# Attention's output turned in 32x32 blocks by VectorE and reloaded through DRAM, in one layer of a hybrid encoder

**Trace summary.** The page is one execution under the profiler, slowest core; times in us unless marked ns, Lnnn a source line. Parts: engine busy times, 40 slices in busy tenths (PEclk is TensorE's granted clock), DMA queues, the critical chain, the costliest instruction groups (busy, mean ns, idle before and its releaser), DMA issues.

```text
span 1003.9 us, 12085 instructions
## 1 busy us (share of the span) xinstructions
PE 986.0 (98%) x4614; PEld 810.5 (81%) x4614; DVE 674.6 (67%) x983; ACT 522.4 (52%) x700; POOL 150.5 (15%) x184
## 2 busy tenths in 40 slices
PE   9999999999999999999999999999999999999995
PEld 6888888888887887877877888789788888888884
DVE  6486875346656653443448457686889889888883
ACT  6744322345545553332452304544588687887783
POOL 1010001121120311121130000012012112121111
PEclk9999999999999999999999999999999999999999
DMA  9476567874361655973284345137899999999994
GB/s 348 144 221 145 134 142 234 252 224 159 135 232 61 244 195 188 348 283 140 95 314 164 105 173 224 55 128 286 345 401 403 380 404 391 392 405 380 403 404 93
DMA packets 125987, 245.27 MB, mean 244 GB/s; under 512 B 69072, under 2 KB 69376, under 8 KB 113600
## 3 DMA queue, kind: packets, MB, share of 16 engines
q1 hardware_dynamic: 105520, 172.51, 47.2%
q0 software_dynamic: 20112, 71.37, 21.6%
q10 hardware_dynamic: 288, 0.52, 0.2%
HBM read 203.07 MB, written 52.08 MB: 254 GB/s over the span
## 4 chain that ended last, share of the span: by engine, by line
PE 67%; issue 26%; DVE 3%; POOL 3%; ACT 1%; DMA 0%; POOLq 0%; SPq 0%; ACTq 0%; DVEq 0%
PE ps L481 16%; PE ps L483 16%; PE ps L482 16%; PE ps L1874 3%; PE ps L1875 3%; PE ps L1847 2%; PE ps L1909 2%; POOL x_exp L858 1%; POOL out_y L869 1%; PE ps L2017 1%; PE ps L2033 1%; PE ps L1968 1%; DVE w_lo L453 1%; PE ps L1891 1%; PE ps L2024 1%
## 5 line engine op out<-in xcount | busy, mean ns | idle before, releaser
L481 PE MATMUL ps<-w_hi,s_hi 128*128 128x512 f32 x640 | 255.6, 399 | 0.8 <-issue 0.8
L483 PE MATMUL ps<-w_lo,s_hi 128*128 128x512 f32 x640 | 249.7, 390 | 0.0
L482 PE MATMUL ps<-w_hi,s_lo 128*128 128x512 f32 x640 | 249.3, 390 | 0.0
L481 PEld LDWEIGHTS ps<-w_hi,s_hi 128*128 128x128 f32 x640 | 120.3, 188 | 26.4 <-issue 2.2
L482 PEld LDWEIGHTS ps<-w_hi,s_lo 128*128 128x128 f32 x640 | 120.3, 188 | 25.3 <-issue 1.0
L483 PEld LDWEIGHTS ps<-w_lo,s_hi 128*128 128x128 f32 x640 | 120.1, 188 | 25.4
L417 DVE TENSOR_TENSOR w_lo<-raw,w_hi 128x2048 fp32r<-128x2048 f32 x40 | 91.6, 2290 | 47.4 <-ACT w_hi L412 47.2
L1016 ACT ACTIVATE stage<-ps,x_rstd 128x512 f32<-128x512 f32 x64 | 44.0, 688 | 140.4 <-PE ps L483 140.0
L412 ACT CAST w_hi<-raw 128x2048 fp32r<-128x2048 f32 x40 | 76.2, 1910 | 16.8 <-DMA raw<-in_w_in 11.2
L453 DVE TENSOR_TENSOR lo_x<-raw_x,hi_x 128x2048 fp32r<-128x2048 f32 x32 | 72.5, 2286 | 6.9 <-ACT hi_x L430 6.9
L453 DVE TENSOR_TENSOR lo_x<-raw_x,w_hi 128x2048 fp32r<-128x2048 f32 x32 | 72.6, 2287 | 5.3 <-ACT w_hi L430 5.2
(11 more groups left out here) (308 smaller groups left out, 1830.7 us busy)
## 6 DMA issues: line engine op xcount, KB each, us to landing
raw<-in_w_in SPq DMA_DIRECT2D x30, 1024.0 KB, 8.5
raw_x<-in_w_gate SPq DMA_DIRECT2D x30, 1024.0 KB, 24.3
raw_x<-in_w_down SPq DMA_DIRECT2D x18, 1024.0 KB, 23.7
raw_x<-in_w_up SPq DMA_DIRECT2D x16, 1024.0 KB, 21.2
raw<-in_w_up SPq DMA_DIRECT2D x16, 1024.0 KB, 22.3
raw<-in_w_down SPq DMA_DIRECT2D x14, 1024.0 KB, 23.2
x_slots<-in_c_empty SPq DMA_DIRECT2D x4, 2112.0 KB, 21.1
x_exp<-x_slots POOLq DMA_DIRECT2D x16, 528.0 KB, 13.6
```

What stands on the lines that cost most here:

```text
L481: nc.tensor.matmul(out, s_h, w_h, start=first, stop=False)
L482: nc.tensor.matmul(out, s_l, w_h, start=False, stop=False)
L483: return nc.tensor.matmul(out, s_h, w_l, start=False, stop=last)
```

**Old kernel.**

| what | value |
|---|---|
| time, median of 3 runs | 1005.37 us (1004.75 to 1006.37) |
| profiled execution, its time and its span | 1005.73 us, 1003.9 us |
| busy share TensorE, weight load, VectorE, ScalarE, GpSimd | 98%, 81%, 67%, 52%, 15% |
| mean granted TensorE clock of the span | 0.996 of full speed |
| chain that ended last, by engine | TensorE 67%, issue 26%, VectorE 3%, GpSimd 3% |
| weight block of `w_in`, issue by SyncE to landing | 1024 KB, median 8.5 us |
| four slot fills `x_slots<-in_c_empty`, issue to landing | 2112 KB each, median 21.1 us; issued 362.4 to 400.9 us |
| fifth fill of `x_slots`, issued at 432.9 us | 1056 KB, 12.5 us to landing; the fill of `out_y` beside it 1024 KB, 16.6 us |
| DMA engines busy, by 10 us from 400 to 460 us | 0.95, 1.02, 0.47, 0.84, 0.97, 0.30 |
| moved in the same stretches, GB/s | 321, 401, 191, 268, 371, 120 |
| TensorE's transposes of `od` | 80 (40 of them of attention's output), median 273 ns |

**Reference program.**

```python
def diff_out(o, g_sub, lam_init, w_diff_o, dtype):
    B, H, T, _ = o.shape
    o = rmsnorm(o, g_sub) * (1.0 - lam_init)
    o = o.transpose(0, 2, 1, 3).reshape(B, T, D_V_W).astype(dtype)
    return jnp.einsum('btv,vd->btd', o, w_diff_o)

# the layer
rq, rk, rv, rg, dq, dk, dv, gr, gd = project(rmsnorm(x, g_mix), w_in, pos, g_q, g_k)   # 1024 -> 8192
m = sigmoid(gr) * retention_out(retention(rq, rk, rv), rg, g_ret, w_ret_o) \
  + sigmoid(gd) * diff_out(diff_attention(dq, dk, dv), g_sub, lam_init, w_diff_o)
x = x + m @ w_out
x = x + hier_moe(rmsnorm(x, g_ffn))     # top-1 group of 4, top-2 of its 4 experts, SwiGLU, 16 experts in all
```

**Patch.** Tiles of `od` are turned by VectorE and through DRAM.

After it has normed a tile of `od`, VectorE transposes it in 32x32 blocks into one of two buffers. SyncE stores the blocks, four stores a tile (two for the 64-row tile), each to its place in a DRAM scratch, so that the scratch holds the transposed tile, and reloads it over `od`. The stores of the first three tiles are issued after weight block 29 and before the fill that belongs to it; after block 33 follow the reloads of these three, the stores of the last two, and their reloads. ScalarE and VectorE split the source from the reloaded tile in SBUF; TensorE's 40 transposes of it and the PSUM banks they took are gone. Counters of the other transposes are moved by that number, and one gate load, whose buffer overlaps the new ones, waits for the last two stores.

```diff
+    od_turned = [at("od_turned0", [P, D_MODEL], f32, X + 98304), at("od_turned1", [P, D_MODEL], f32, X + 102400)]
...
+    od_T = scratch("od_T", TT * D_MODEL, P)
...
+        def store_od(t):
+            sp.wait_ge(od_blocks, t + 1)
+            columns = od_T[t * D_MODEL:(t + 1) * D_MODEL, :].rearrange("(j a) (q b) -> q a j b", a=BLOCK, q=STRIPS, b=BLOCK)
+            for q in range(od_strips(t)):
+                blocks = od_turned[t % 2][q * BLOCK:(q + 1) * BLOCK, :].rearrange("a (j b) -> a j b", b=BLOCK)
+                sp.dma_start(columns[q], blocks).then_inc(od_stored[t], 16)
+
+        def reload_od(t):
+            sp.wait_ge(od_stored[t], 16 * od_strips(t))
+            columns = od_T[t * D_MODEL:(t + 1) * D_MODEL, 0:P if t < PT else SAMPLE].rearrange("(k p) c -> p k c", p=P)
+            sp.dma_start(od_columns(t), columns).then_inc(x_in[t], 16)
+
         for n in range(4, N0):
             dense_load(n)
+            if n == BPC * 15 - 1:
+                for t in range(3):
+                    store_od(t)
+            if n == BPC * 16 + 1:
+                for t in range(3):
+                    reload_od(t)
+                for t in range(3, TT):
+                    store_od(t)
+                for t in range(3, TT):
+                    reload_od(t)
             if n % BPC == 1 and n // BPC - 3 in DVE_CHUNKS:
                 store_turned(n // BPC - 3)
             g = n - FILL_AT
...
         pool.wait_ge(ro_squared, UNITS)
+        for t in range(3, TT):
+            pool.wait_ge(od_stored[t], 16 * od_strips(t))
         load_gate("gr", 0, 4)
...
+        def od_hi(t):
+            rows = P if t < PT else SAMPLE
+            act.wait_ge(x_in[t], 32)
+            nc.scalar.copy(s_hi[:, :, t * P:t * P + rows], od_columns(t)).then_inc(shi_ready, 2)
...
             if r >= 16:
-                source_hi(1, r - 16)
+                od_hi(r - 16)
...
-        source_hi(1, PT)
+        od_hi(PT)
         root()
...
+        def turn_od(t):
+            rows = slice(0, P if t < PT else SAMPLE)
+            dve.wait_ge(src_ready, t + 1)
+            if t >= 2:
+                dve.wait_ge(od_stored[t - 2], 16 * od_strips(t - 2))
+            v.transpose(od_turned[t % 2][rows], od[rows, t, :]).then_inc(od_blocks, 1)
...
+            v.tensor_tensor(lo, od_columns(t), hi.bitcast(f32), ALU.subtract).then_inc(slo_ready, 2)
...
             if r in (4, 6, 8, 10, 12):
                 norm_attention((r - 4) // 2)
+                turn_od((r - 4) // 2)
...
             if r >= 16:
-                source_lo(1, r - 16)
-        source_lo(1, PT)
+                od_lo(r - 16)
+        od_lo(PT)
...
-        def attended_source(t):
-            pe.wait_ge(src_ready, t + 1)
-            source(1, t, od[:, t, :])
...
             tile_state(r)
-            if r >= 16:
-                attended_source(r - 16)
-        attended_source(PT)
```

More of the change, by code:

```diff
@@ L336, in build @@
     state_ready, state_evacuated, state_stored = sem("state_ready"), sem("state_evacuated"), sem("state_stored")
-    src_ready, src_transposed = sem("src_ready"), sem("src_transposed")
+    src_ready, src_transposed, od_blocks = sem("src_ready"), sem("src_transposed"), sem("od_blocks")
+    od_stored = [sem(f"od_stored{t}") for t in range(TT)]
     gate_in = [sem(f"gate_in{i}") for i in range(5)]
@@ L537, in first_block, with od_strips, od_columns @@
         return t[:, k0 // 4, k0 % 4 * COLS:((k1 - 1) % 4 + 1) * COLS]
+    BY_PE = source_unit(2, 0)
+    def od_strips(t):
+        return STRIPS if t < PT else SAMPLE // BLOCK
+    def od_columns(t):
+        rows = P if t < PT else SAMPLE
+        return od[:, t, :].rearrange("p (k c) -> p k c", k=KC)[:, :, 0:rows]
     def source_column(s, t, half):
@@ L834, in _ @@
         for t in range(1, TT):
-            pool.wait_ge(src_transposed, source_unit(3, t) + 2)
+            pool.wait_ge(src_transposed, source_unit(3, t) - BY_PE + 2)
             load_residual(t)
@@ L962, in source_hi @@
                 u = source_unit(s, t) + half
-                act.wait_ge(src_transposed, u + 1)
+                act.wait_ge(src_transposed, u - BY_PE + 1)
                 if len(halves) == 1 and half == 0:
@@ L1315, in source_lo, with od_lo @@
                                 hi.bitcast(f32), ALU.subtract).then_inc(slo_ready, 1)
+        def turn_od(t):
[4 more added lines that the diff above has]
+            v.transpose(od_turned[t % 2][rows], od[rows, t, :]).then_inc(od_blocks, 1)
+        def od_lo(t):
+            rows, c0 = P if t < PT else SAMPLE, t * P
+            dve.wait_ge(shi_ready, source_unit(1, t) + 2)
+            hi = s_hi[:, :, c0:c0 + rows]
+            lo = s_lo[:, :, c0:c0 + rows] if t < PT else s_hi[:, :, c0 + rows:c0 + 2 * rows]
+            v.tensor_tensor(lo, od_columns(t), hi.bitcast(f32), ALU.subtract).then_inc(slo_ready, 2)
         def sum_halves(bank, n):
@@ L1840, in source @@
                 u = source_unit(s, t) + half
-                if u == 0:
+                if u == BY_PE:
                     pe.wait_ge(tr_evacuated, len(mixes))
-                if u >= 2:
+                if u >= BY_PE + 2:
                     pe.wait_ge(slo_ready, u - 1)
```

**Effect.** Run time went up by 0.53%.

The changed kernel took 1012.6 us (median of 5 runs, 1009.8 to 1013.3), the kernel before 1005.44 (1004.75 to 1008.65). The ratio, taken over all these runs and not from the two medians, which lie 7.2 us apart, is 1.0053, 95% interval 1.004 to 1.0067: slower by half a per cent, or about 5.3 us.

The account below looks back on a forecast made before the run. The prediction took TensorE, busy 98% of the span, to bound the kernel where the change acts. It summed 1005.4 - 2.7 + about 5.5 = 1008 and predicted 1008.0 us, range 1002.0 to 1013.0.

Parts of the forecast that it names:

- The direction and the place: At weight blocks 29 to 31: the 2,112 KB fill leaves only after about 429 us, delaying block 31; slower, chance 0.65.
- The gain of 2.7 us out of 5.8: Removed TensorE transposes: about 5.8 us in all, only 2.7 gained, those before the end of the last retention product.
- The late stores and reloads: In the last chunk: the late stores and reloads of turned tiles fit there; no time was added for them.
- The step that failed: SyncE's queue before weight block 31: fill about 6 us, third store about 2 more, landing near 461 instead of 453.53.
- The stall: Behind block 31, VectorE finishes split, norm, transpose and retention copy 6 to 7 us after TensorE wants them; summed as about 5.5.
- The store's term: SyncE's queue ahead of weight block 31: the third tile's store adds about 2 us to the fill's about 6.
- The sum: Whole kernel: 1005.4 us, less 2.7 gained, plus about 5.5 lost, gives 1008.

**Why the prediction was right, and where it was not.**

The main cause: the change makes SyncE stop with its queue at the stores of the third turned tile, and a fill of 2,112 KB in the same queue, of the experts' slots in DRAM, that was issued at 400.9 us leaves at 431.0 instead, right ahead of weight blocks 30 and 31, the two of the last chunk beside retention. Block 31 lands late, VectorE's split of it and the norm, the transpose of the fifth tile and the copies that stand behind this split end late, and TensorE waits. That costs 4.36 us in two steps of the retention stage (17.54 us for 13.18). With this one fill sent out at 324.5 us, ahead of all the stores, and everything else as changed, the wait was gone and the kernel became faster than before, 0.9981 (0.9969 to 0.9994), where the change itself measured 1.0053.

The size of the wait can be added up. Before, VectorE had the decayed scores for that step ready at 460.2 us, and TensorE came for them at 462.4, so there were 2.2 us to spare. In the changed kernel the late block takes 3.6 us and VectorE's transpose of the fifth tile 1.25; 4.85 less 2.2 is 2.6, and TensorE waited 2.51. So the transpose has a part in the wait, but alone it fits into the spare time: with the fill sent early it was there, and TensorE did not wait.

- *The direction and the place.* The prediction said that the fill would leave only behind the third tile's turn, at about 429 us, that block 31 would be the one to come late, and that TensorE would wait for VectorE behind it, with nothing later giving it back. It left at 431.0, block 31 was cast at 458.76 us (453.53 before), and TensorE waited 2.51 us for the decayed scores of the next step. That a block comes late behind fills shows in the kernel before too: block 31, issued at 434.33 us behind two smaller fills, was cast only at 453.53, 19.2 us later, where a block's median from issue to landing is 8.5. The Trainium skill, page "DMA: Bandwidth & Descriptors", section "Queues, rings and completion order", says that each DMA engine takes up the descriptors of one ring in order. The trace fits that.

- *The gain of 2.7 us out of 5.8.* The prediction held that only the transposes ahead of the last retention product count, since a gate that returns from DRAM sets VectorE's start. With the turning left out altogether (no block transposes, no stores, no reloads), TensorE came to the next stage 5.8 us earlier, VectorE's first gating of retention's output only 3.2 us, and the kernel gained 2.4 us (ratio 0.9976, 0.9963 to 0.9988); the rows that the 5.8 came from add up to 5.7. With the wait for that half of the gate that is loaded second taken out too, by using the first one twice, it gained 5.2 us (0.9948, 0.9931 to 0.9964), and no wait of TensorE was left in this stage; so its 0.81 us at 535.91 in the kernel before, for which the row names no engine, hang on the gate too. The size was right, and that the gate bounds. The reason given for it was not quite: the prediction had the last chunk's own z stored and reloaded as the gate. The half awaited is one of `z_rg`, an earlier chunk's output, which GpSimd loads into the buffer that the last chunk's tiles (`z_gr`) leave from. In the kernel before it waited 5.07 us for the last of these stores:

```profile
513.57 0.88 POOL L709 DMA_DIRECT2D gate<-z_rg  x1 [5.07 <-DMA z_gr<-stage]
```

- *The late stores and reloads.* The prediction said that they fit in the last chunk. With all of them in place and the fill sent early, VectorE's first evacuation of the next stage came at 509.44 us, and at 509.45 with no turning at all. This held.

- *The step that failed: "2.1 MB at some 370 GB/s is about 6 us, the third store about 2 more, so I expect block 31 near 461".* The sum took the whole fill as delay, as if the queue had no free time. It had: before, the DMA share was 0.15 from 425 to 430 us and 0.65 in the next five. The kernel before with the fill alone held back to 426.17 us lost nothing (0.9999, 0.9989 to 1.0009), and block 31 was cast at 454.33. What counts is how far the fill leaves behind the point where it still fits: at 429.14, with the stores widened to rows of 4 KB, it cost 3.4 us more. These 3 us from 426.17 to 429.14 are VectorE's transpose of the third tile (1.25 us) and SyncE's issue of its stores (1.7). In the changed kernel block 31 came 5.2 us later than before, of which 1.63 us are no effect of the change (TensorE was that late since the attention stage), so 3.6 us where the prediction had 7.5. The stall, put at 6 to 7 us and taken into the sum as 5.5 without a reason, was a wait of 2.51 us.

- *The store's term.* If the "about 2 us" for the third store are meant as traffic, no run shows them. Written in 4 KB rows, the stores left the engines at shares of 0.28 and 0.35 from 420 to 430 us, and the kernel stayed at 1.0047 (1.0028 to 1.0065). The changed kernel's stores with their packets of 128 bytes do fill the engines (a share of 1.10 at 190 GB/s from 420 to 425 us), but from the fill's issue to block 31's cast it took no longer with them (27.8 us) than with no stores at all (28.2, the fill alone held back). What the third tile's stores did cost is SyncE's time, 2.24 us to issue the four of them, by which the fill left later.

- *The term that was missing.* TensorE's clock. Behind the wait the granted clock was 0.70 from 465 to 470 us, a mean between its two levels of 1.2 and 2.4 GHz, and TensorE took 7.30 us from that wait's end to the next step's retention product; with the fill sent early the same stretch took 5.60. So about 1.7 us of the 4.36 are slow matmuls and 2.7 us the wait. A late block was charged with its wait only. The Trainium skill, page "TensorE: Matmul & The Clock Gate", Part 1, says that the idle array's clock is 1.2 GHz and the busy one's 2.4. The trace shows both levels: behind this wait the same pairs of matmuls start 0.80 and 0.86 us apart, in the kernel before 0.44 and 0.43.

- *The sum.* Forecast were 2.7 us gained and 5.5 lost, so 2.6 us over the kernel before; measured were 2.1 gained net of the gate (5.63 less 3.51) and 4.36 lost, so 2.2 over, in the profiled executions. That the two come so close is in part luck: the block's delay was taken twice too long, and the clock behind the wait at nothing. The five runs together came out at 5.3 us over, and their median of 1012.6 us lies near the upper end of the range, 1013.0. Two of them lie at 1010 us and three near 1013. The slower three have a mean granted clock of 0.991 to 0.993, the others 0.994 and 0.996. By the estimate of 1010 us times these differences, the slower ones lost 1 to 5 us of full clock more. Only an execution at 0.996 was profiled, so where they lost it stays open. With the fill put back ahead of the stores an execution at 0.991 was: there the clock fell not only behind the wait at 466 us, but also from 540 to 545 us, behind the gate (0.66), and from 700 to 705 (0.66; the kernel before fell to 0.68 near there, the changed kernel's profiled execution did not).

**What to carry to other kernels.**

An in-order queue that carries waits as well as loads makes every later load wait for what the wait needs: when work is put into it, look first at what stands behind the new wait, and move what is not urgent (here a fill of slots into which the first rows go after 650 us) ahead of it or far away. Charge a moved transfer only with what goes beyond the queue's free time, which the DMA share of short windows shows. And before a removal from the busiest engine is counted in full, look for the next chain that starts from another point: here a gate, loaded from DRAM into a buffer that the last chunk has to leave first, let 2.4 of 5.8 us through.

**What the runs showed of the hardware that was not expected.**

Whether TensorE's clock fell behind a wait was not a matter of the wait's length alone. After a wait of 2.51 us (the changed kernel) the granted clock was 0.70 in the five microseconds from 465; after one of 4.18 us (the fill put back ahead of the stores) it was 0.56 and then 0.76; after one of 3.09 us (the stores widened to rows of 4 KB) it stayed at 1.00, and the next pairs of matmuls started 0.53 and 0.43 us apart. The windows of the fill put back and of the wide stores from 465 us on (the last three columns: granted clock, DMA share, GB/s):

```profile
465.00:470.00 5.00, 3.51 (x9) 2.17 (x9) 2.28 (x6) 0.51 (x2) 0.00 (x0) 0.56 0.01 3
470.00:475.00 5.00, 5.00 (x18) 3.81 (x17) 0.28 (x1) 0.00 (x0) 0.00 (x0) 0.76 0.14 10
```

```profile
465.00:470.00 5.00, 4.28 (x19) 3.25 (x20) 1.74 (x6) 0.51 (x2) 0.00 (x0) 1.00 0.08 31
```

From the end of the wait to the next step's retention product, the first of these took 8.46 us, the changed kernel 7.30, and the wide stores 5.70, against 5.60 without a wait. A second place shows the same: behind a wait of 2.13 to 2.15 us in the next stage the clock stayed at 1.00 in the changed kernel and with the fill sent early, and was 0.66 in the five-microsecond slice behind it with the fill put back and with the wide stores.

Issuing a store can hold SyncE for long. One of the changed kernel's stores of 128 KB in packets of 128 bytes, issued at 405.05 us behind a fill and a weight block, took it 12.18 us; with rows of 4 KB no store took more than 3.04. It cost no time here, as SyncE had caught up before the third tile was turned: it still waited 4.0 us for that.
